# Entries of the stages of a two-block transformer: first tile sent ahead, hi products first, the second mixer's output projection begun before the last head's values

## The chip, the cores and the metric

One core of one Trainium2 chip runs the whole program. The metric is device time in microseconds (us) of one execution; the time of a kernel is the median of its runs.

## The reference

256 tokens of width 1024 go through two blocks of layers in float32. Every layer is a residual: h plus something of a normed h.

```python
# first block, x: (1, 256, 1024)
h = x + gla_mixer(rms_norm(x, attn_norm[0]), ...)           # 4 heads, chunked gated linear attention
h = h + swiglu(rms_norm(h, ffn_norm[0]), ...)               # 1024 -> 2816 -> 1024
kv = rms_norm(h, kv_norm) @ sb_w_kv                         # shared keys and values
h = h + stick_breaking_mixer(rms_norm(h, attn_norm[1]), k, v, ...)
h = h + moe_swiglu(rms_norm(h, ffn_norm[1]), ...)           # top 2 of 8 experts, 1024 -> 3584 -> 1024
x = rms_norm(h, final_norm)
# second block
h = rms(x, norm_mix_g)
x = x + mixer(h, ...)   # 8 softmax heads with decay, 4 mLSTM heads, 4 HGRN2 heads, then @ w_out
h = rms(x, norm_ffn_g)
u = causal_dwconv(h @ w_up, conv_w) + conv_b                # 3 taps
x = x + (silu(gate) * up) @ w_down                          # gate, up = split(u)
```

In the second mixer the three groups of heads are normed per head; the mLSTM part is multiplied by sigmoid(b_o) and the HGRN2 part by silu(c_g) before `@ w_out`.

## The kernel before

Tokens lie on the partitions in two tiles of 128 (`TT` = 2). h, the residual, stays on the chip for the whole run, and all weights stream in from memory in pieces of 128 x 2048 numbers (1 MB). TensorE (PE) multiplies in a reduced float32 form, so each product is made of three: every weight piece is split in a rounded high half `wh` (ScalarE, ACT; lines 441 and 1056) and the remainder `wl` (VectorE, DVE; lines 448 and 1592; for some pieces GpSimd, POOL). Activations are split alike into `xTh` (ACT, line 869) and `xTl` (DVE, line 1271). `mm3` (lines 2030 to 2034) issues hi x hi, hi x lo and lo x hi for one k of 8.

Each engine has its own program, written out by hand in the order in which its instructions run; counters (semaphores) tie them together. `hi.upto(i)` on ACT and `lo.upto(i)` on DVE or POOL place the weight splits up to piece i at that point in the engine's order; `turn` and `take` give PE's outputs their banks.

The places that the change touches are the entries of stages. At an entry the outputs of a projection in PE's banks are added to h (DVE, `add_h` line 1358, line 1549 after the first FFN, line 1720 after the MoE), then comes the norm: the square with its sum (ACT, line 878), mean and inverse root (POOL, lines 731 and 741), scaling into `xn` (DVE, line 1288; 1286 with a gain row at n3), four transposes for each half of 512 columns of a tile (PE, `transposes`, line 2011), the copy out with the norm's gain (DVE `evac`, line 1345), then `split_x` on ACT and DVE. A tile has two halves, so a norm has four "quarters", numbered 2 * tile + half. The entries are named by their norms: n0 (kernel's start), n1 (first FFN, f1), n2 (keys and values) with q2 for the queries of the same rows, n3 (MoE), n4 (second mixer; two norms folded into one scaling), n5 (second FFN, f2). `keep` (line 2001) lets PE multiply the identity by itself, n times, into an unused bank; it shows as two records for each.

At n1 and n5 `ffn` (line 2228) runs the transposes of tile 0, 8 fillers, `first(0)` with the transposes of tile 1 inside, `first(1)`; each `first` multiplies one tile by the first gate and up piece. Then `turned` transposes the result of both tiles, `fm` goes on with the next piece, and `down` multiplies the first activations. In f2 the product passes a convolution of three taps (ACT, `last_tap`, line 975), silu (line 983) and a product on DVE (line 1542).

The MoE is followed by n4: the last expert's rows are scattered back by a matmul (line 2481), four adds (line 1720) put them to h, and lines 1728 to 1739 take h times the final norm's gain, the two mean squares of each tile and one scaling by both roots. PE runs 12 fillers, the transposes of tile 0, 7 fillers, those of tile 1, then piece `cig` for both tiles and 32 matmuls of 16 columns for the gate rows (line 2541), then `cqf`.

At the second mixer's end PE computes the mLSTM heads (`lstm_scores`, `lstm_values`, lines 2667 to 2677), each head's weights coming from DVE (`weighted`, line 1927), and transposes the first half of the mixed outputs between them; `out_proj("w2")` then multiplies quarter by quarter. Its second half waits for `o_done`: DVE's denominators (lines 1952 to 1956), the per-head norm (line 1919, roots from ACT) and the two gates (lines 1962 and 1969).

## Time and profile before

| what | value |
|---|---|
| median of 3 runs | 1807.79 us (1805.88 to 1810.42) |
| profiled execution | 1808.73 us, its span 1806.7 us |
| mean granted TensorE clock | 0.995 of full speed |
| busy share of the span | PE 98%, DVE 77%, ACT 63%, POOL 7% |

The span is what the profiler saw of the execution; some 2 us lie around it. Times in the rows are counted from the span's start. An engine's row of the timeline gives start, busy time, engine, line of the kernel, operation, output and inputs, count, and in brackets the time for which the engine stood idle before it with what released it. Matmuls overlap in their records: the distance of two starts is what one costs PE.

### The profile page before, as it was taken

What the parts mean: (1) busy time and instruction counts of PE and PEld (TensorE: products, weight loads), DVE (VectorE), ACT (ScalarE), POOL (GpSimd) and SP (SyncE); (2) the same over time, 40 slices, a digit from 0 to 9 for tenths busy, and PEclk for the clock granted to TensorE, in tenths of its full rate; (3) what the DMA queues carried; (4) which work ended last, traced back from release to release, by engine and by line L of the source; (5) the groups of instructions that cost most, each with busy time, mean ns of one, the idle gap of its engine ahead of it and who ended that gap; (6) DMA issues with size and microseconds to landing.
All of it is one profiled execution on the core that took longest, in us unless ns stands there. A gap on an engine that the chain in (4) does not pass through costs nothing.

```text
span 1806.7 us, 25543 instructions
## 1 busy us (share of the span) xinstructions
PE 1772.1 (98%) x9872; PEld 1534.6 (85%) x9872; DVE 1399.9 (77%) x1153; ACT 1137.0 (63%) x950; POOL 127.9 (7%) x137
## 2 busy tenths in 40 slices
PE   7999999999999999999999999999999999899999
PEld 6779999998888888888888888888888798789998
DVE  6566455646898989889889889898988879767775
ACT  6335444463677777777777777777777735736553
POOL 7000000000110000000000000000000008500000
PEclk9999999999999999999999999999999999999999
DMA  7445565541899999999999989999989844315561
GB/s 238 164 142 190 183 206 167 184 155 71 299 389 348 349 373 355 381 366 323 384 371 358 372 323 389 357 359 381 370 325 377 280 135 141 117 67 181 196 210 47
DMA packets 244500, 479.78 MB, mean 266 GB/s; under 512 B 11776, under 2 KB 80154, under 8 KB 244394
## 3 DMA queue, kind: packets, MB, share of 16 engines
q1 hardware_dynamic: 243385, 476.43, 73.8%
q10 hardware_dynamic: 1008, 1.84, 0.3%
q8 instruction: 79, 1.29, 0.3%
q14 instruction: 28, 0.22, 0.0%
HBM read 477.18 MB, written 1.05 MB: 265 GB/s over the span
## 4 chain that ended last, share of the span: by engine, by line
PE 89%; DVE 7%; ACT 2%; issue 1%; DMA 0%; POOL 0%; DVEq 0%; ACTq 0%; SPq 0%; POOLq 0%
PE bank L2032 28%; PE bank L2034 27%; PE bank L2033 27%; DVE wl L448 1%; PE bank L2443 1%; PE bank L2399 1%; DVE xT L1345 1%; DVE xTl L1271 0%; PE bank L2001 0%; PE bank L2011 0%; PE bank L2480 0%; PE bank L2481 0%; PE bank L2157 0%; DVE arena L1393 0%; DMA h<-in_x 0%
## 5 line engine op out<-in xcount | busy, mean ns | idle before, releaser
L1592 DVE TENSOR_TENSOR wl<-raw,wh 128x2048 fp32r<-128x2048 f32 x224 | 514.6, 2304 | 89.3 <-ACT wh L1056 88.2
L1056 ACT ACTIVATE wh<-raw 128x2048 fp32r<-128x2048 f32 x224 | 429.6, 1919 | 131.5 <-PE bank L2034 131.5
L2032 PE MATMUL bank<-wh,xTh 128*128 128x512 f32 (+1 forms) x1184 | 462.8, 391 | 7.3 <-DVE xTl L1271 3.8
L2034 PE MATMUL bank<-wh,xTl 128*128 128x512 f32 (+1 forms) x1184 | 455.5, 385 | 0.0
L2033 PE MATMUL bank<-wl,xTh 128*128 128x512 f32 (+1 forms) x1184 | 454.9, 384 | 0.0
L448 DVE TENSOR_TENSOR wl<-raw,wh 128x2048 fp32r<-128x2048 f32 x112 | 254.7, 2292 | 69.0 <-ACT wh L441 67.3
L2032 PE MATMUL bank<-xTh,wh 128*128 128x256 f32 x960 | 273.4, 285 | 0.4 <-issue 0.4
L2033 PE MATMUL bank<-xTl,wh 128*128 128x256 f32 x960 | 272.4, 284 | 0.0
L2034 PE MATMUL bank<-xTh,wl 128*128 128x256 f32 x960 | 272.3, 284 | 0.0
L2032 PEld LDWEIGHTS bank<-wh,xTh 128*128 128x128 f32 x1184 | 223.3, 189 | 51.2 <-issue 4.5
L2034 PEld LDWEIGHTS bank<-wh,xTl 128*128 128x128 f32 x1184 | 223.0, 188 | 45.0
L2033 PEld LDWEIGHTS bank<-wl,xTh 128*128 128x128 f32 x1184 | 223.4, 189 | 41.6
L1592 DVE TENSOR_TENSOR wl<-arena,wh 128x2048 fp32r<-128x2048 f32 x112 | 255.4, 2286 | 0.1
L1056 ACT ACTIVATE wh<-arena 128x2048 fp32r<-128x2048 f32 x112 | 215.2, 1922 | 50.3 <-PE bank L2034 50.0
L441 ACT ACTIVATE wh<-raw 128x2048 fp32r<-128x2048 f32 x116 | 219.5, 1912 | 40.6 <-PE bank L2034 32.6
L2032 PEld LDWEIGHTS bank<-xTh,wh 128*128 128x128 f32 x960 | 184.9, 193 | 2.5 <-issue 0.9
L2033 PEld LDWEIGHTS bank<-xTl,wh 128*128 128x128 f32 x960 | 184.9, 193 | 0.7
L2034 PEld LDWEIGHTS bank<-xTh,wl 128*128 128x128 f32 x960 | 184.9, 193 | 0.0
L2032 PE MATMUL bank<-wh,arena_r 128*128 128x512 f32 x448 | 175.1, 391 | 0.0
L2034 PE MATMUL bank<-wh,arena_r 128*128 128x512 f32 x448 | 174.4, 389 | 0.0
L2033 PE MATMUL bank<-wl,arena_r 128*128 128x512 f32 x448 | 174.3, 389 | 0.0
L2034 PEld LDWEIGHTS bank<-wh,arena_r 128*128 128x128 f32 x448 | 84.1, 188 | 17.6
(398 smaller groups left out, 1788.1 us busy)
## 6 DMA issues: line engine op xcount, KB each, us to landing
raw<-in_moe_w_up SPq DMA_DIRECT2D x112, 1024.0 KB, 7.4
arena<-in_moe_w_gate SPq DMA_DIRECT2D x96, 1024.0 KB, 7.2
raw<-in_moe_w_down SPq DMA_DIRECT2D x96, 1024.0 KB, 7.1
raw<-in_w_up SPq DMA_DIRECT2D x22, 1024.0 KB, 5.6
raw<-in_moe_w_gate SPq DMA_DIRECT2D x16, 1024.0 KB, 8.0
arena<-in_moe_w_down SPq DMA_DIRECT2D x16, 1024.0 KB, 7.8
raw<-in_gla_w_in SPq DMA_DIRECT2D x12, 1024.0 KB, 8.0
raw<-in_w_in SPq DMA_DIRECT2D x12, 1024.0 KB, 5.9
```

Of the source, the lines that this page charges most:

```text
L441: nc.scalar.activation(wh[:, i % NW, :], raw[:, i % NR, :], ACT.Copy).then_inc(hi_ready[ph], 1)
L448: V.tensor_tensor(wl[:, i % NW, :], raw[:, i % NR, :], wh[:, i % NW, :].bitcast(F32), ALU.subtract).then_inc(lo_of[i][0], 1)
L1056: V.activation(wh[:, s, :], src, ACT.Copy).then_inc(sg("hi_moe"), 1)
L1345: ins = V.tensor_tensor(dst[:, 4 * half:4 * half + 4, t * P:(t + 1) * P], ps, gains.unsqueeze(2).to_broadcast([P, 4, P]), ALU.mult)
L1592: V.tensor_tensor(wl[:, s, :], moe_raw(c)[0], wh[:, s, :].bitcast(F32), ALU.subtract).then_inc(lo_moe, 1)
L2032: T.matmul(o, xh, yh, start=first, stop=False)
L2033: T.matmul(o, xh, yl, start=False, stop=False)
L2034: return T.matmul(o, xl, yh, start=False, stop=last)
L2399: ins = T.matmul(bank[b][:, k * S:(k + 1) * S], part[:, t, ks], oh2[:, t, :], start=(t == 0 and part is xnh), stop=(t == TT - 1 and part i ...
L2443: ins = T.transpose(bank[4][:, k * P:(k + 1) * P], eact[:, n % 2, k * P:(k + 1) * P], ident[:, :])
```

## The change

Ten edits in one, all at the entries:

- `xn` is scaled in two halves of 512 columns, and PE's transposes wait for their half alone.
- Where a fresh input meets its first weights (`first`, `fm(..., fresh)`, the new `tm_first`, and every part of `out_proj`), PE issues the 8 products that need only `xTh` of a half, then waits for `xTl` and issues the other 4.
- n1 and n5: the transposes of tile 0 stand inside the last part of the output projection, after 6 of its 12 matmuls; the 8 fillers go. On DVE one of three weight splits moves behind the adds of tile 0. `turned` runs after 9 matmuls of the next piece instead of 24.
- n2: tile 0 goes through PE first, tile 1's transposes stand inside the first projection; fillers 6 and 7 become 4 and 4.
- q2: the 8 fillers go; ACT splits quarters ahead of its copies of values.
- MoE's last pass and n4: DVE adds, gains, squares (ACT) and scales tile 0 in halves ahead of tile 1; the last mean needs one small operation behind the last square; gate rows run between the matmuls of the second `cig` tile; fillers 12 and 7 become 12 and 4.
- Second mixer: 8 fillers ahead of the first head's values, the last head's values inside the first part of `out_proj`; denominators of both tiles together; HGRN2's root and gate on POOL; the mLSTM gate is multiplied by the values ahead of the root.
- f2: ACT's function table for silu is loaded during n5, and the taps of the first piece come ahead of the next weight splits.

```diff
-                    C(V.tensor_scalar(xn[:, t, :], h[:, t, :], rstd[:, t:t + 1], None, ALU.mult), "xn_ready")
+                    for half in range(2):
+                        hs = slice(half * 512, (half + 1) * 512)
...
+                            C(V.tensor_scalar(xn[:, t, hs], h[:, t, hs], rstd[:, t:t + 1], None, ALU.mult), "xn_ready")
...
                 if n in ("n1", "n5"):
+                    lo.upto(pos["f1" if n == "n1" else "f2", 0, "u"])
                     scale(0)
                     add(1, [0])
                     evac(n, dsts, None, order(False)[0:2])
+                    split_x(n, quarters(n), [0])
                     add(1, [1])
-                    split_x(n, quarters(n), [0, 1])
+                    split_x(n, quarters(n), [1])
                     scale(1)
...
-            last = add_h("wo", lambda: lo.upto(pos[("wo", 1), 1] + 2))
+            last = add_h("wo", lambda: lo.upto(pos["f1", 0, "g"]))
```

PE, the parts of an output projection, and the new pieces:

```diff
+            def ffn_tile(x, t):
+
+                n0 = n_xn[0]
+                n_xn[0] += 2
+                return lambda: transposes(x, lambda t, half: pe.wait_ge(sg("xn_ready"), n0 + half + 1), order(False)[2 * t:2 * t + 2])
...
+                    for k in range(4):
+                        if k == 3:
+                            amid()
+                        kk = 4 * half + k
+                        T.matmul(ps[:, :], xh[:, kk, ts], h_[:, k, :], start=(kk == 0), stop=False)
+                        T.matmul(ps[:, :], xh[:, kk, ts], l_[:, k, :], start=False, stop=False)
+                    if nm == "w2" and (c, t, half) == (0, 0, 0):
+                        lstm_values(BH - 1)
+                    for i in ((2 * half, 2 * half + 1) if nm == "swo" else (2 * half + t,)):
+                        x_low(x, (i,))
                     for k in range(4):
                         kk = 4 * half + k
-                        ins = mm3(ps[:, :], xh[:, kk, ts], xl[:, kk, ts], h_[:, k, :], l_[:, k, :], kk == 0, kk == KD - 1)
+                        ins = T.matmul(ps[:, :], xl[:, kk, ts], h_[:, k, :], start=False, stop=(kk == KD - 1))
...
                 for t in range(TT):
-                    x_low(x, (2 + t,) if nm != "swo" else (2, 3))
                     for c in range(2):
-                        part(c, t, 1)
+                        part(c, t, 1, late if c and t else lambda: None)
...
-                transposes(x, x_in, order(False)[0:2])
-                keep((f, "tm", 0), 8)
-                first(0, lambda: transposes(x, x_in, order(False)[2:4]))
+                first(0, ffn_tile(x, 1))
                 first(1)
```

The MoE's last pass on DVE, and PE behind it:

```diff
+                    y_low(0)
+                    if last:
+                        add_expert(0, 0)
+                        y_low(1)
...
+                        with_gain(0, 0)
+                        add_expert(0, 1)
...
+                        with_gain(0, 1)
+                        return
...
+            first_means(0, 3)
+            last_mean(0, 4)
+            add_last(0)
             scale_both(0)
...
-            norm("n4", {(0, 0): 12, (1, 0): 7})
-            x_low("n4", (0, 1))
-            tm(("cig",), [0])
-            x_low("n4", (2, 3))
-            tm(("cig",), [1])
+            keep(("n4", 0, 0), 12)
+            norm("n4", order(False)[0:2])
+            keep(("n4", 1, 0), 4)
...
+            tm_first(("cig",), "n4", 1, second_tile, gate_rows)
```

The second mixer's end (POOL, DVE, PE):

```diff
+            G(V.tensor_tensor(o4, o4, rstd[:, 16:16 + TT * CH].rearrange("p (t g) -> p t g", t=TT).unsqueeze(3)
+                              .to_broadcast([P, TT, CH, HD]), ALU.mult))
+            G(V.tensor_tensor(o_c, o_c, cg, ALU.mult), "o_gated")
...
-            scaled(o_c, 16, CH)
-            dve.wait_ge(sg("cg_act"), 1)
-            C(V.tensor_tensor(o_c, o_c, cg, ALU.mult))
+            dve.wait_ge(sg("gates"), 1)
+            C(V.tensor_tensor(bog, bog, o_b, ALU.mult))
...
+            for _ in range(8):
+                T.matmul(bo[0][:, 0:P], ident[:, :], ident[:, :], start=True, stop=True)
             lstm_values(0)
             keep(("yy", 0, 0), 4)
             transposes("yy", lambda t, half: pe.wait_ge(sg("o_a"), 1), order(True)[0:2])
-            for hd in range(1, BH):
-                lstm_values(hd)
+            lstm_values(1)
+            lstm_values(2)
```

How the order moves at three of these places. First DVE at n1, from the weight splits ahead of the adds (lines 448, then 449) to the second tile's scaling. Before:

```order
L448 TENSOR_TENSOR wl<-raw,wh 128x2048 x3
L1358 TENSOR_TENSOR h<-h,bank 128x512 x2
L1288 TENSOR_SCALAR xn<-h,rstd 128x1024
L1358 TENSOR_TENSOR h<-h,bank 128x512
L1345 TENSOR_TENSOR xT<-bank,vT 128x4x128 x2
L1358 TENSOR_TENSOR h<-h,bank 128x512
L1271 TENSOR_TENSOR xTl<-xT,xTh 128x4x128 x2
L1288 TENSOR_SCALAR xn<-h,rstd 128x1024
```

Now:

```order
L449 TENSOR_TENSOR wl<-raw,wh 128x2048 x2
L1407 TENSOR_TENSOR h<-h,bank 128x512 x2
L449 TENSOR_TENSOR wl<-raw,wh 128x2048
L1324 TENSOR_SCALAR xn<-h,rstd 128x512 x2
L1407 TENSOR_TENSOR h<-h,bank 128x512
L1394 TENSOR_TENSOR xT<-bank,vT 128x4x128 x2
L1303 TENSOR_TENSOR xTl<-xT,xTh 128x4x128
L1407 TENSOR_TENSOR h<-h,bank 128x512
L1303 TENSOR_TENSOR xTl<-xT,xTh 128x4x128
L1324 TENSOR_SCALAR xn<-h,rstd 128x512 x2
```

The third weight split stands behind the two adds of tile 0, the scaling is in halves, and the first low half (1271, now 1303) comes ahead of tile 1's second add (1358, now 1407).

Second, DVE behind the MoE (h plus the expert's rows, line 1720, now 1769 and 1822; gain, line 1728, now 1793; means; scaling, line 1739, now behind the last row shown). Before, from the last of four adds:

```order
L1720 TENSOR_TENSOR h<-h,bank 128x512
L1728 TENSOR_TENSOR xn<-h,arena 128x1024
L1727 REGISTER_ALU
L1728 TENSOR_TENSOR xn<-h,arena 128x1024
L1733 TENSOR_SCALAR ms<-ssq 128x1
L1734 TENSOR_SCALAR ms<-ssq 128x1
L1735 SCALAR_TENSOR_TENSOR ms<-ms 128x1
L1739 TENSOR_SCALAR xn<-xn,rstd 128x1024
```

Now, from the first half's gain of tile 0:

```order
L1793 TENSOR_TENSOR xn<-h,arena 128x512
L1767 REGISTER_ALU
L1769 TENSOR_TENSOR h<-h,bank 128x512
L1793 TENSOR_TENSOR xn<-h,arena 128x512
L1801 TENSOR_SCALAR ms<-ssq 128x1
L1802 SCALAR_TENSOR_TENSOR ms<-ssq,ms 128x1
L1803 TENSOR_SCALAR ms<-ssq 128x1
L1804 SCALAR_TENSOR_TENSOR ms<-ms 128x1
L1810 SCALAR_TENSOR_TENSOR ms<-ssq,ms 128x1
L1822 TENSOR_TENSOR h<-h,bank 128x512
```

Tile 0's means come before any add of tile 1's, and one of five small operations (line 1810) waits for the last square.

Third, PE where the output projection begins (2675 to 2677, now 2835 to 2837: a head's values). Before, the last two heads and the first products:

```order
L2675 MATMUL bank<-arena 128x65
L2676 MATMUL bank<-arena 128x65
L2677 MATMUL bank<-arena 128x65
L2675 MATMUL bank<-arena 128x65
L2676 MATMUL bank<-arena 128x65
L2677 MATMUL bank<-arena 128x65
L2032 MATMUL bank<-wh,xTh 128x512
L2033 MATMUL bank<-wl,xTh 128x512
L2034 MATMUL bank<-wh,xTl 128x512
```

Now, behind head 2's values:

```order
L2218 MATMUL bank<-wh,xTh 128x512
L2219 MATMUL bank<-wl,xTh 128x512
L2218 MATMUL bank<-wh,xTh 128x512
L2219 MATMUL bank<-wl,xTh 128x512
L2218 MATMUL bank<-wh,xTh 128x512
L2219 MATMUL bank<-wl,xTh 128x512
L2218 MATMUL bank<-wh,xTh 128x512
L2219 MATMUL bank<-wl,xTh 128x512
L2835 MATMUL bank<-arena 128x65
L2836 MATMUL bank<-arena 128x65
L2837 MATMUL bank<-arena 128x65
L2226 MATMUL bank<-wh,xTl 128x512 x4
```

Eight high products stand ahead of the last head's values and four low ones behind them.

## Rows read from the trace of the kernel before

**Rows 1.** Page, part 1: busy time, share of the span, instructions of each engine

```profile
PE 1772.1 (98%) x9872; PEld 1534.6 (85%) x9872; DVE 1399.9 (77%) x1153; ACT 1137.0 (63%) x950; POOL 127.9 (7%) x137
```

**Rows 2.** Page, part 4: the chain that ended last, share by engine

```profile
PE 89%; DVE 7%; ACT 2%; issue 1%; DMA 0%; POOL 0%; DVEq 0%; ACTq 0%; SPq 0%; POOLq 0%
```

**Rows 3.** Timeline of PE, n1: start, us, engine line op out<-in xcount [idle<-releaser]

```profile
125.08 0.39 PE L2034 MATMUL bank<-wh,xTl 128*128 128x512 f32 x1
125.83 1.09 PE L2011 MATMUL bank<-ident,xn 128*128 128x128 f32 x8 [0.36 <-DVE xn L1288]
126.76 1.95 PE L2001 MATMUL bank<-ident 128*128 128x128 f32 x16
129.61 0.36 PE L2032 MATMUL bank<-wh,xTh 128*128 128x256 f32 x1 [0.90 <-DVE xTl L1271]
...
137.06 0.35 PE L2032 MATMUL bank<-wh,xTh 128*128 128x256 f32 x1 [0.60 <-DVE xTl L1271]
...
142.88 0.28 PE L2032 MATMUL bank<-xTh,wh 128*128 128x256 f32 x1
```

**Rows 4.** Timeline of DVE at n1

```profile
114.67 6.70 DVE L448 TENSOR_TENSOR wl<-raw,wh 128x2048 fp32r<-128x2048 f32 x3
...
125.02 0.75 DVE L1288 TENSOR_SCALAR xn<-h,rstd 128x1024 f32<-128x1024 f32 x1 [2.34 <-POOL rstd L741]
```

**Rows 5.** Timeline of ACT and PE at n2

```profile
320.07 1.06 ACT L878 ACTIVATE xn<-h 128x1024 f32<-128x1024 f32 x1 [1.59 <-DVE h L1549]
...
325.32 0.47 PE L2032 MATMUL bank<-wh,xTh 128*128 128x512 f32 x1 [0.41 <-DVE xTl L1271]
```

**Rows 6.** Timeline of ACT and PE at q2

```profile
371.15 1.29 ACT L869 ACTIVATE xTh<-arena 128x512 fp32r<-128x512 f32 x2
...
372.61 0.36 PE L2032 MATMUL bank<-xTh,wh 128*128 128x256 f32 x1 [0.40 <-issue]
```

**Rows 7.** Timeline of DVE at n3

```profile
445.25 1.28 DVE L1286 SCALAR_TENSOR_TENSOR xn<-h,rstd,rs_home 128x1024 f32<-128x1024 f32 x1 [0.90 <-POOL rstd L741]
```

**Rows 8.** Timeline of DVE and PE at the MoE's tail and n4

```profile
1437.46 2.47 DVE L1720 TENSOR_TENSOR h<-h,bank 128x512 f32<-128x512 f32 x4
...
1449.28 0.47 PE L2032 MATMUL bank<-wh,xTh 128*128 128x512 f32 x1 [0.41 <-DVE xTl L1271]
...
1460.28 3.64 PE L2541 MATMUL bank<-ws,xT 128*128 128x16 f32 x32
```

**Rows 9.** Windows: us, PE PEld DVE ACT POOL busy (x), PEclk, DMA share, GB/s

```profile
1463.00:1468.00 5.00, 5.00 (x32) 5.00 (x32) 0.86 (x5) 1.25 (x1) 1.17 (x1) 0.66 0.35 107
1580.00:1587.00 7.00, 6.59 (x19) 5.48 (x20) 5.60 (x17) 3.93 (x6) 0.00 (x0) 0.51 0.01 2
```

**Rows 10.** Timeline of PE and DVE at w2

```profile
1574.51 0.41 PE L2675 MATMUL bank<-arena 128*128 128x65 f32 x2 [1.70 <-DVE arena L1927]
...
1580.41 0.69 PE L2675 MATMUL bank<-arena 128*128 128x65 f32 x2 [1.16 <-DVE arena L1927]
...
1588.02 0.69 DVE L1969 TENSOR_TENSOR xn<-xn,arena 128x512 f32<-128x512 f32 x1
...
1592.42 1.03 PE L2011 MATMUL bank<-ident,xn 128*128 128x128 f32 x8
```

**Rows 11.** Timeline of PE at n5 and the second FFN

```profile
1606.94 1.03 PE L2011 MATMUL bank<-ident,xn 128*128 128x128 f32 x8
...
1623.92 0.28 PE L2032 MATMUL bank<-xTh,wh 128*128 128x256 f32 x1
...
1638.20 0.50 PE L2032 MATMUL bank<-wh,acth 128*128 128x512 f32 x1 [1.73 <-DVE actl L1542]
```

**Rows 12.** Timeline of DVE and POOL, two-input operations

```profile
1490.74 1.09 DVE L1371 TENSOR_TENSOR arena<-arena 128x256 f32<-128x256 f32 x1
...
1500.49 0.42 DVE L1371 TENSOR_TENSOR arena<-arena 128x256 f32<-128x256 f32 x1
...
366.43 2.66 POOL L748 TENSOR_TENSOR xTl<-arena,xTh 128x512 fp32r<-128x512 f32 x2 [44.23 <-ACT xTh L869]
```

More of the change, by code:

```diff
@@ L1544, in ffn, with last @@
                 lo.upto(min(pos[f, NJ1 - 1, "d"] + 2, len(pieces) - 1))
-                def last(t):
-                    for half in range(2):
+                def last(t, some=range(2)):
+                    for half in some:
                         hs = h[:, t, half * 512:(half + 1) * 512]
@@ L1707, in experts, with y_low @@
                                                 xTh[:, ks, :].bitcast(F32), ALU.subtract).then_inc(sg("moe_xl"), 1)
-                    for half in range(2):
+                    def y_low(half):
                         hs = slice(half * 512, (half + 1) * 512)
@@ L1743, in _, with add_last @@
-            both_means(1)
-            ssqs[0] += 2 * TT
-            tile_first("n4", [(xT, "norm_mix_g_2", 0)], lambda: scale_both(1))
+                for half in range(2):
+                    hs = slice(half * 512, (half + 1) * 512)
+                    C(V.tensor_scalar(xn[:, t, hs], xn[:, t, hs], rstd[:, 2 * t + 1:2 * t + 2], None, ALU.mult), "xn_ready")
+            def add_last(half):
+                dve.wait_ge(sg("moe_scfull"), more * 8 + (8 * NPAIR - 2 + 2 * half))
+                hs = h[:, 1, half * 512:(half + 1) * 512]
+                V.tensor_tensor(hs, hs, bank[4 + 2 * half][:, :], ALU.add).then_inc(sg("moe_h"), 1)
+                dve.wait_ge(sg("moe_h"), more * 8 + (8 * NPAIR + half))
@@ L1747, in _ @@
+            scale_both(1)
+            evac("n4", n4_to, None, order(False)[2:4])
+            split_x("n4", quarters("n4"), [2, 3])
+            ssqs[0] += 4 * TT
             for t in range(TT):
@@ L2001, in keep, with transposes @@
                     T.matmul(ps[:, 0:P], ident[:, :], ident[:, :], start=True, stop=True)
-            def transposes(n, ready, parts=order(False), idle={}):
+            def transposes(n, ready, parts=order(False)):
                 for t, half in parts:
-                    if (t, half) in idle:
-                        keep((n, t, half), idle[t, half])
                     ready(t, half)
@@ L2023, in x_low, with norm @@
                     pe.wait_ge(*xl_at[nm, i])
-            def norm(n, idle={}):
+            def norm(n, parts=order(False)):
                 n0 = n_xn[0]
-                n_xn[0] += TT
-                transposes(n, lambda t, half: pe.wait_ge(sg("xn_ready"), n0 + t + 1), idle=idle)
+                n_xn[0] += len(parts)
+                transposes(n, lambda t, half: pe.wait_ge(sg("xn_ready"), n0 + 2 * (t - parts[0][0]) + half + 1), parts)
             def mm3(o, xh, xl, yh, yl, first, last):
@@ L2065, in tm, with out_proj, part @@
                     done(ins, nm + (t,))
-            def out_proj(nm, between={}):
-                def part(c, t, half):
+            def out_proj(nm, between={}, late=lambda: None):
+                def part(c, t, half, amid=lambda: None):
                     lab, i = (nm, c, t), pos[(nm, c), half]
@@ L2366, in _ @@
                     logits(0)
-                transposes("n3", lambda t, half: pe.wait_ge(sg("xn_ready"), n_xn[0] - TT + t + 1), order(False)[2 * t:2 * t + 2])
+                norm("n3", order(False)[2 * t:2 * t + 2])
                 keep("pos", 6)
```

269 lines of the change are left out of this document (185 added, 84 removed).

## The prediction

> **What bounds the kernel now.** The page's busy line comes first: TensorE (PE) is busy 98% of the span [rows 1], and by the chain of waits PE holds 89% of what ended last, VectorE (DVE) 7%, ScalarE (ACT) 2% [rows 2]. So nothing off PE matters unless PE waits for it, and nothing on PE goes away: no weight matmul is removed. What can go is time in which PE idles, runs filler matmuls (line 2001, identity by identity) or runs at half clock. All three sit at the entries, where one stage's output must be added to h, normed, transposed, split and only then multiplied. The next view is therefore PE's timeline at each entry: the reader looks at the bracket behind a row (idle time and its releaser) and at the line-2001 rows. Then DVE's and ACT's timelines there say what PE waited for, and the view by windows says what clock was granted.
>
> The sum is made on the profiled execution, 1808.73 us; the median of the three runs is 1807.79, 0.94 lower, so I take 0.94 off at the end. A measurement of this kernel can tell about 0.3%, 5.4 us, from no change.
>
> **First FFN's entry (n1).** The last matmul of the output projection is issued at 125.08, transposes follow at 125.83 after 0.36 idle, then 16 filler records, and the first FFN matmul starts at 129.61 after another 0.90; the second tile's starts at 137.06 after 0.60; the next weight piece starts at 142.88 [rows 3]. The second tile's 48 matmuls take 137.06 to 142.88, so a 128x256 matmul costs PE 0.121 us; a 128x512 one costs 0.229, by cig's 48 from 1449.28 to 1460.28 [rows 8]. From the projection's end (125.08 + 0.23 = 125.31) to 142.88 PE needs 96 x 0.121 = 11.6 and twice 8 transposes at 0.93 (125.83 to the fillers at 126.76): 13.4 us. It takes 17.6. The rest, **4.2 us**, is fillers and waits. The change puts the first tile's transposes inside the last part of the output projection, six matmuls (1.4 us) before its end; copying a quarter out (0.69, a DVE op of that size in rows 10) and rounding it (0.65, half of ACT's 1.29 in rows 6) come to 1.34, so those six just cover them. Hi products come first: 8 matmuls (0.97 us) cover the low half's 0.69. Is the scaled row there in time? Before, three weight splits in a row (6.70 us from 114.67) kept DVE from the adds until 121.4; behind the adds DVE waited 2.34 us for the norm's square and root, and scaled at 125.02 [rows 4]. With one split (a third of the 6.70, 2.2) moved behind the adds, scaling could come at 122.8 to 123.0 and its halves end near 123.4 and 123.9; PE arrives with the transposes at 123.9 (125.31 - 6 x 0.229), so it waits for nothing or a few tenths. The split moved back is due near 129; the next piece's low half comes at about 138.2 and PE wants it at 138.6, the tightest point here. I take the whole 4.2. Bounds: 0 (same waits inside the projection, which also hold its last six matmuls) and 4.2.
>
> **KV entry (n2).** PE now starts the projections at 325.32 [rows 5]. The change sends the first tile to PE first, but ACT's order still squares the second tile (320.07, 1.06 us) before it rounds the first, so the rounded input comes at about 324.0; PE starts near there, and the hi-first order then leaves 0.5 us to win. Filler matmuls fall from 13 to 8, so about 2.1 us of idle stand there: a half-clock spell would cost up to 1.7 (by the price at n4 below). Bounds -1.2 and +0.5; I take 0, nearer to the upper end less the risk.
>
> **Query entry (q2).** PE fills for about 2.1 us to 372.61 (8 filler matmuls, about 1.9 us as in rows 3, and 0.40 idle less the last one's drain) because ACT does a value copy first and rounds two quarters (1.29) at 371.15, and DVE takes the low halves after that [rows 6]. Rounding is moved ahead of a value copy (0.6, the size of one rounding) and PE needs only the first hi quarters: start near 371.3, **1.3 us**. Bounds 0 and 2.1.
>
> **MoE entry (n3).** The one scaling of 1.28 us [rows 7] comes in two halves, transposes start a half (0.64) earlier, and the copies behind follow: **0.8**. Bounds 0.3 and 0.9. At the kernel's first norm halving costs about 0.1 by one more DVE op's start.
>
> **MoE tail and n4.** DVE does four adds (2.47 us from 1437.46), then gains, means and scaling; the first cig matmul starts at 1449.28, the gate rows (32 small matmuls, 3.64 us) at 1460.28, and the next pieces at about 1463.8 [rows 8]. The change does tile 0 alone: two adds, half gains and half squares, and tile 0 no longer stands behind tile 1's adds and gains. From its last add, near 1438.9, come a half gain (0.6), a half square (0.7), a small op with POOL's root (0.9), a half scaling (0.5) and some 0.6 for four changes of engine: 1442.2 to 1442.3, and by copy and rounding the first cig matmul near 1444.5. Behind it PE needs 48 x 0.23 = 10.9, 0.9 of transposes and 3.6 of gate rows, now set between the cig matmuls; I add 0.9 for the second quarter, since on ACT a square of tile 1 (half of 1.06 and its readout) stands ahead of that rounding, and 0.3 for small ones: end near 1461.1 instead of 1463.8, 2.7 us. Around 1463 to 1468 the granted clock was 0.66 [rows 9], so a part of that stretch ran at 1.2 GHz instead of 2.4; PE had just run the gate rows, 16 columns each. Lost there: 5 x (1 - 0.66) = 1.7 us. With wide matmuls between the gate rows I take 1.5 of it. Together **4.2**; bounds 0 and 5. The level stretch behind hangs on DVE and ACT, whose chain starts from these pieces, so it shifts with them.
>
> **Second mixer's output (w2).** PE idles 1.70 us at 1574.51 for DVE's weighting and 1.16 at 1580.41 for the last head's; the second transposes are at 1592.42 [rows 10], and the granted clock over 1580 to 1587 was 0.51 [rows 9]. Eight filler matmuls now fill the 1.70, and the last head's values go into the first part of the projection behind its eight hi matmuls. PE ends head 2 at about 1579.1 (the 1.16 idle begins at 1579.25) and starts the projection there; three parts (36 x 0.227 = 8.2) plus the last head (0.7) take it to 1588.0 at full clock, 4.4 to 4.5 us earlier than 1592.42. It needs o_done by then. Now DVE's last multiply (1588.02, 0.69) ends at 1588.7 [rows 10]; one of two operations behind the root goes and the denominators are taken for both tiles at once (three of eight small ones fewer), so 1587.0. POOL takes two two-input gate operations; its nearest rows are 2.66 for two [rows 12], 1575.8 to 1578.6 by my order, long before they are needed. **4.5**; bounds 0 (half clock stays and o_done late) and 5.
>
> **Second FFN's entry (n5).** It is n1 once more, without the 0.36 wait: from 1606.94 to the next piece at 1623.92 [rows 11] it takes 17.0 and needs the same 13.4; of the 3.6 I take **3.5**. Its tightest point: the weight low half at 1615.5 for PE at 1615.9. Behind it PE waits 1.73 us (1.9 start to start) at 1638.20 for the first product of the convolved FFN [rows 11], in whose chain ACT loads a function table. The load moves into the norm, the turned rows come after 9 instead of 24 matmuls (1.8 us earlier): the product is ready about 1.6 us before PE, **1.9**. Bounds 0 and 1.9.
>
> Sum: -0.1 + 4.2 + 0 + 1.3 + 0.8 + 4.2 + 4.5 + 3.5 + 1.9 = **20.3 us**; 1808.73 - 20.3 - 0.94 = 1787.5.
>
> **Weighed against a rule.** Where POOL and DVE overlapped, both were slow: DVE's two-input op took 1.09 us at 1490.74 and 0.42 at 1500.49 [rows 12]. The gates put on POOL could slow DVE so. In their 2.8 us DVE's ops read PSUM and one SBUF operand, but if POOL starts late, the low split that comes at about 1579.1 falls in them, the last head's weights come 0.8 us later, and PE with them: sum 19.5. The Trainium skill, page "SBUF — State Buffer", section "SBUF: two separate sides", says a DVE op with two SBUF inputs and a GpSimd op that reads SBUF hold a shared pair of ports exclusively, the other blocked for the whole instruction. By that rule the collision is only this one; the 1.09 agrees.
>
> **Rivals.**
> 1. The waits come back elsewhere (0.18): the pieces that I find tight (scaled half against the last projection part at n1 and n5, weight low halves at 138 and 1615, tile 1's square on ACT at n4) are late. For it: rooms of 0.4 to 0.9 us on hand-made timelines. Against: each chain has one step fewer than before. Half of the sum then goes, 10 us: 1797.6.
> 2. The collision of POOL and DVE (0.06): by the row that took 2.6 times as long, up to 1 us for each of three ops around 1579, and o_done late with them: 1788 to 1791.
> 3. The change doesn't do what it says (0.04): as at n2, where one engine's order undoes another's. If the same holds at n1, n4 and n5 only q2, n3 and w2 are left, 6.6 us: 1801.2; with w2's clock still half, 1803.5, no difference.
> 4. Slower (0.02): the half clock. PE loses 5 to 8 filler matmuls at each of n1, n2, q2 and n5; ahead of the half clock at 1580 it had idled 1.70 and 1.16 us [rows 9, 10]. Each us at half costs 0.5 us. The whole sum is eaten from 41 us more at half, and a loss can be measured from 52; spells of 14 us behind each of the four entries, 56 in all, give 1787.5 + 28 = 1815.5. Against: after n1's transposes PE now has no gap to fall in. The Trainium skill, page "TensorE: Matmul & The Clock Gate", says in its Part 1 that an idle PE is throttled to 1.2 GHz, which speaks against taking fillers out; rows 9 agree on the level.
>
> **How the numbers follow.** My forecast, 1783 to 1793, has 0.70. The range takes in rival 1's and ends at 1800; below, 1782 stands for a half-clock spell less and n2's upper bound. Faster by over 0.3% (below 1802.4) are forecast, rivals 1 and 2 and part of 3, 0.95; within it 0.03; slower 0.02.
>
> **What would show it.** Right: no line-2001 rows and no gap over 0.4 us between the projection's end and the next FFN piece at n1 and n5, 13.4 us between; clock 1.0 over w2's first 7 us; the second transposes of w2 near 1588 less what was won before (11 us), so 1577; f2's first product without a wait; cig's first matmul 8 us behind the last MoE matmul or less. Wrong: a wait for the scaled row inside the last projection part, a wait for wl at the second weight piece, half clock behind n2 or q2.

## The result and the profile after

The changed kernel takes 1798.42 us (median of five runs, 1796.67 to 1800.57); the kernel before, beside it, 1807.65. The ratio is 0.9945, 95% interval 0.9934 to 0.9956: 9.2 us less, where 20.3 were forecast. It is faster by over 0.3%, and the time lies near the top of the range, where rival 1 (1797.6) put it.

The profiled execution took 1796.67 us, the fastest of the five, so the two traces show 12.1 us of difference and the medians 9.2. The page of the changed kernel, busy shares and the chain that ended last, against [rows 1, 2]:

```profile
PE 1762.8 (98%) x9824; PEld 1523.3 (85%) x9824; DVE 1402.1 (78%) x1166; ACT 1138.7 (63%) x958; POOL 131.4 (7%) x139
...
PE 90%; DVE 6%; ACT 1%; issue 1%; POOL 0%; DMA 0%; ACTq 0%; DVEq 0%; SPq 0%; POOLq 0%
```

PE is busy 9.3 us less, which is fillers and half clock, and the share of DVE in the chain fell by a point. PE is still the bound. Since no weight matmul went, the difference can be followed from one start on PE to the next. All numbers are starts of PE's rows in the two profiles:

| stretch on PE | before | change | won | forecast |
|---|---|---|---|---|
| first GLA piece to f1's second weight piece (n1) | 124.45 | 121.45 | 3.0 | 4.2 |
| f1's first down product to the keys (n2) | 181.05 | 182.73 | -1.7 | 0 |
| last values to the queries (q2) | 13.25 | 11.93 | 1.3 | 1.3 |
| first router product to the MoE (n3) | 17.10 | 15.31 | 1.8 | 0.8 |
| MoE, to its last scatter matmul | 976.81 | 978.38 | -1.6 | 0 |
| last scatter matmul to `cqf` (n4) | 25.36 | 26.15 | -0.8 | 2.7 |
| `cqf` to the first mLSTM values | 110.74 | 109.27 | 1.5 | 1.5 |
| first mLSTM values to f2's second piece (w2, n5) | 49.41 | 42.49 | 6.9 | 8.0 |
| f2's second piece to its first down product | 14.27 | 12.38 | 1.9 | 1.9 |
| all else (start, between, end) | | | -0.2 | -0.1 |

q2 and f2 came out as reckoned, and so did w2 up to its second transposes (4.5 of the 6.9 us). n1 and n5, n2 and n4 did not. At n1 the timeline of PE in the changed kernel answers to [rows 3]:

```profile
124.65 1.18 PE L2105 MATMUL bank<-ident,xn 128*128 128x128 f32 x8 [0.31 <-DVE xn L1324]
...
127.43 0.36 PE L2395 MATMUL bank<-wh,xTh 128*128 128x256 f32 x1 [0.22 <-ACT xTh L878]
...
140.15 0.28 PE L2126 MATMUL bank<-xTh,wh 128*128 128x256 f32 x1
```

The fillers are gone, but PE now waits for the scaled row inside the projection, and again for the rounded quarter behind it. DVE and POOL there answer to [rows 4]:

```profile
121.09 2.29 DVE L449 TENSOR_TENSOR wl<-raw,wh 128x2048 fp32r<-128x2048 f32 x1
124.11 1.01 DVE L1324 TENSOR_SCALAR xn<-h,rstd 128x512 f32<-128x512 f32 x2 [0.72 <-POOL rstd L742]
...
122.46 0.97 POOL L741 TENSOR_SCALAR ms<-ssq 128x1 f32<-128x1 f32 x1 [36.10 <-ACT xn L887]
123.52 0.55 POOL L742 TENSOR_TENSOR rstd<-ms,cst 128x1 f32<-128x1 f32 x1
```

POOL's mean of one column takes 0.97 us and ends when DVE's weight split has ended (121.09 + 2.29 = 123.38). In the kernel before, where DVE stood idle at that moment, the same operation took 0.19, by POOL's timeline there:

```profile
124.09 0.19 POOL L740 TENSOR_SCALAR ms<-ssq 128x1 f32<-128x1 f32 x1 [37.97 <-ACT xn L878]
```

So from the end of the adds (121.06) to the scaling it is 3.05 us, where [rows 4] had 2.34. The trace of the kernel before had shown the like elsewhere: beside a weight split of DVE, and two operations with two inputs behind it, POOL's line 846 took 3.13 us, and 0.93 for almost the same columns when they were over:

```profile
1498.28 2.29 DVE L448 TENSOR_TENSOR wl<-raw,wh 128x2048 fp32r<-128x2048 f32 x1
1500.49 0.42 DVE L1371 TENSOR_TENSOR arena<-arena 128x256 f32<-128x256 f32 x1
1500.94 0.50 DVE L1372 TENSOR_TENSOR arena<-arena 128x256 f32<-128x256 f32 x1
...
1498.50 3.13 POOL L846 TENSOR_SCALAR arena<-arena,vT 128x255 f32<-128x255 f32 x1
...
1502.55 0.93 POOL L846 TENSOR_SCALAR arena<-arena,vT 128x254 f32<-128x254 f32 x1
```

At n2 and n4 the rows are these, ACT and PE of the changed kernel against [rows 5, 8]:

```profile
319.65 1.06 ACT L887 ACTIVATE xn<-h 128x1024 f32<-128x1024 f32 x1 [3.92 <-DVE h L1598]
...
321.26 1.29 ACT L878 ACTIVATE xTh<-xT 128x512 fp32r<-128x512 f32 x2 [0.46 <-ACT xn L887]
...
1435.84 0.40 PE L2626 MATMUL bank<-actl,arena_r 128*128 128x512 f32 x1
...
1444.20 0.56 PE L2176 MATMUL bank<-wh,xTh 128*128 128x512 f32 x1 [2.34 <-DVE h L1822]
...
1453.63 0.47 PE L2176 MATMUL bank<-wh,xTh 128*128 128x512 f32 x1 [0.43 <-ACT xTh L878]
...
1461.98 0.27 PE L2126 MATMUL bank<-xTh,wh 128*128 128x256 f32 x1
```

At n2 the square stands ahead of the rounding, as forecast, and PE starts at 322.04 after 2.9 us without work. At n4 cig starts 8.36 us behind the last MoE matmul instead of 10.87, yet the reason is not a norm: PE waits for an add to h (line 1822). The clock by windows of the changed kernel, against [rows 9]:

```profile
321.00:326.00 5.00, 3.96 (x12) 3.21 (x13) 2.36 (x4) 1.26 (x2) 0.70 (x2) 0.66 0.35 108
444.00:449.00 5.00, 5.00 (x45) 4.84 (x45) 2.65 (x8) 2.35 (x2) 0.00 (x0) 1.00 0.00 0
1444.00:1449.00 5.00, 4.80 (x14) 3.85 (x15) 3.00 (x10) 2.07 (x5) 0.71 (x1) 0.66 0.01 2
1575.00:1582.00 7.00, 7.00 (x37) 5.98 (x38) 5.75 (x14) 4.54 (x6) 0.00 (x0) 1.00 0.00 1
```

The half clock left w2 and the stretch behind `cqf`, as forecast, and also n3; but it now falls at n2 and at cig, after PE has idled there. A stretch at half clock is called a spell below.

### The profile page after: what moved, and what is told of

Same layout as the page of the kernel before. It is cut to its first block, busy times and chain, and to the rows that moved or that the text cites. A ratio compares the mean times of both kernels' runs of the same rounds, so it can differ in the third digit from the quotient of the medians.

```text
span 1794.5 us, 25496 instructions
## 1 busy us (share of the span) xinstructions
PE 1762.8 (98%) x9824; PEld 1523.3 (85%) x9824; DVE 1402.1 (78%) x1166; ACT 1138.7 (63%) x958; POOL 131.4 (7%) x139
## 4 chain that ended last, share of the span: by engine, by line
PE 90%; DVE 6%; ACT 1%; issue 1%; POOL 0%; DMA 0%; ACTq 0%; DVEq 0%; SPq 0%; POOLq 0%
PE bank L2126 26%; PE bank L2128 26%; PE bank L2127 26%; PE bank L2588 1%; DVE wl L449 1%; PE bank L2218 1%; PE bank L2226 1%; PE bank L2219 1%; PE bank L2544 1%; PE bank L2176 1%; DVE xT L1394 1%; PE bank L2177 0%; PE bank L2395 0%; PE bank L2183 0%; PE bank L2396 0%
## 5 line engine op out<-in xcount | busy, mean ns | idle before, releaser
L2126 PE MATMUL bank<-wh,xTh 128*128 128x512 f32 x1008 | 399.5, 396 | 3.1 <-DVE wl L449 2.4
L2128 PE MATMUL bank<-wh,xTl 128*128 128x512 f32 x1008 | 393.4, 390 | 0.0
L2127 PE MATMUL bank<-wl,xTh 128*128 128x512 f32 x1008 | 392.5, 389 | 0.0
L2126 PE MATMUL bank<-xTh,wh 128*128 128x256 f32 x944 | 268.0, 284 | 0.0
L2128 PE MATMUL bank<-xTh,wl 128*128 128x256 f32 x944 | 267.1, 283 | 0.0
L2127 PE MATMUL bank<-xTl,wh 128*128 128x256 f32 x944 | 267.1, 283 | 0.0
L2126 PEld LDWEIGHTS bank<-wh,xTh 128*128 128x128 f32 x1008 | 189.4, 188 | 41.4 <-DVE wl L449 2.8
L2128 PEld LDWEIGHTS bank<-wh,xTl 128*128 128x128 f32 x1008 | 189.2, 188 | 40.6
L2127 PEld LDWEIGHTS bank<-wl,xTh 128*128 128x128 f32 x1008 | 189.6, 188 | 37.7
L2126 PEld LDWEIGHTS bank<-xTh,wh 128*128 128x128 f32 x944 | 181.1, 192 | 1.8 <-issue 0.5
```

The source lines that it names most:

```text
L2126: T.matmul(o, xh, yh, start=first, stop=False)
L2127: T.matmul(o, xh, yl, start=False, stop=False)
L2128: return T.matmul(o, xl, yh, start=False, stop=last)
```

## The experiments

Twelve kernels were run. `again` is the changed kernel and `before_again` the kernel before; the others are the changed kernel with one edit, `n4_wait` with two, `best` with three repairs. Seven were executed once (1792.6 to 1800.1 us, `before_again` 1808.8); which spells fall in one execution weighs more there than the edit, so of these only the steps on PE are compared.

**The change and the kernel before, each a second time.** No edit.

> The changed kernel itself, a second time. Its first profile has half-clock spells of 3.4 us at 14.3, 321.5 and 1444.5 us and a MoE whose wide matmuls take 227.5 ns each where the kernel before shows 227.1 (1.5 us over the MoE). Theory A (both belong to the program): the spells stand at the same three places and the MoE, from the end of the first expert's scatter near 580 to the last one's near 1433.1, again takes 853.1 us. Theory B (both belong to the run): spells move or vanish, and the MoE's length comes out anywhere between 851.7 and 853.1.

> The kernel before, a second profile. Theory A (a spell at half clock belongs to its place): 446.8, 1464.0 and 1580.0 (6.8 us) again, so the 2.4 us that w2 lost to the clock were the kernel's to win. Theory B (spells come and go between runs): at least one of the three is missing or elsewhere, and the MoE takes 854.7 or 856.0 us, whichever.

`again` took 1797.2 us (median of 4; ratio 0.9935, 0.9919 to 0.9952). Its profile has the clock of these windows:

```profile
321.00:326.00 5.00, 3.63 (x9) 2.93 (x10) 2.36 (x4) 1.40 (x4) 0.74 (x2) 0.66 0.30 108
445.00:450.00 5.00, 5.00 (x32) 5.00 (x31) 1.56 (x4) 1.07 (x1) 0.00 (x0) 0.66 0.00 0
1445.00:1450.00 5.00, 5.00 (x16) 3.96 (x16) 2.89 (x9) 1.82 (x5) 0.73 (x2) 0.66 0.02 5
```

Spells fell at n2 and cig again, and at n3, which had kept full clock in the first profile; one that the first profile has at 14.3 us is gone, and another stands at 49.2. At n3 the step to the MoE took 16.91 us instead of 15.31: with the clock alike, n3's edit won 17.10 - 16.91 = 0.2 us, and 1.6 of its 1.8 was one spell of 3.4 us that did not fall in that execution. The MoE took 854.67 us from its first to its last scatter in `again` and 856.02 in the first profile, 854.66 in the kernel before: its 1.4 us belong to the execution (theory B). The kernel before, on the other hand, repeated itself to 0.1 us, spells and all:

```profile
446.00:451.00 5.00, 4.83 (x30) 4.74 (x30) 2.13 (x5) 1.94 (x2) 0.00 (x0) 0.66 0.00 0
1463.00:1468.00 5.00, 5.00 (x31) 5.00 (x31) 0.86 (x5) 1.29 (x1) 1.17 (x1) 0.66 0.38 119
1580.00:1587.00 7.00, 6.58 (x19) 5.43 (x20) 5.60 (x17) 3.93 (x6) 0.00 (x0) 0.51 0.01 2
```

**n2: the rounding ahead of the second square.** On ACT:

```diff
-            norm(lambda t: [("f1", "acc", t, 0), ("f1", "acc", t, 1)])
+            norm(lambda t: [("f1", "acc", t, 0), ("f1", "acc", t, 1)], tiles=[0])
+            split_x(quarters("n2")[0:1], written="kv_x")
+            norm(lambda t: [("f1", "acc", t, 0), ("f1", "acc", t, 1)], tiles=[1])
+            split_x(quarters("n2")[1:4], written="kv_x", at=1)
...
-            split_x(quarters("n2"), written="kv_x")
```

> At n2 the changed kernel's PE starts its first projection at 322.04, 5.8 us behind the last FFN matmul, after 2.9 us without work, and runs at half clock from 321.5 to 324.9. Theory A: ACT squares tile 1 (1.25 us) ahead of rounding tile 0, and that order holds PE. With ACT rounding quarter 0 first, then the square of tile 1, PE starts near 319.6, and the end of n2's projections comes 1 to 2 us earlier, 3.5 if the half clock does not fall there. Theory B: the second tile's transposes, now wanted 2.4 us earlier, take the wait over, and less than 0.7 us is won.

1791.75 us (ratio 0.9909, 0.9893 to 0.9926). ACT and PE there:

```profile
318.87 0.63 ACT L878 ACTIVATE xTh<-xT 128x512 fp32r<-128x512 f32 x1 [3.17 <-DVE xT L1396]
319.62 1.06 ACT L887 ACTIVATE xn<-h 128x1024 f32<-128x1024 f32 x1
...
319.65 0.47 PE L2178 MATMUL bank<-wh,xTh 128*128 128x512 f32 x1 [0.25 <-ACT xTh L878]
```

PE starts 2.36 us earlier. The projections then take 12.37 instead of 11.89 (a profile of the change's n2 without a spell), so 1.9 us are won, and no spell fell: theory A. Of the change's n2, 1.3 to 1.6 us (13.22 to 13.49 against 11.89) is the half clock and 1.9 the order on ACT. The median lies 5.4 us under that of `again`, more than this step: the profile of `again` has four spells before its last 10 us, this one none, and three of the four stand where this edit touches nothing. Why they went is open.

**n4: the wait split in two, with and without ACT's order.** `n4_bank` has the first two pieces of this diff, `n4_wait` all three:

```diff
-            pe.wait_ge(sg("moe_h"), more * 8 + (8 * NPAIR + 1))
-            rtm = take("rtm")
+            pe.wait_ge(sg("moe_h"), more * 8 + 8 * NPAIR)
+            rtm = [None]
...
                 norm("n4", order(False)[2:4])
+                pe.wait_ge(sg("moe_h"), more * 8 + (8 * NPAIR + 1))
+                rtm[0] = take("rtm")
...
+            split_x(quarters("n4")[1:2])
             square_h(1, 1)
-            split_x(quarters("n4")[1:2])
```

> At n4 the changed kernel's PE idles 2.34 us and starts cig at 1444.20, released by the last add to h. Theory A: it waits for that add only because one wait in front of cig covers two banks; cig's own bank is free an add earlier, the rounded quarter is there at 1442.0. With the wait split in two and ACT rounding quarter 1 ahead of the last square, cig starts 2.1 us earlier against the last MoE matmul (6.1 us behind it instead of 8.2), and cqf starts 2 to 4 us earlier (4 if the half-clock spell at 1444.5 goes too). Theory B: the rounded quarter, the low half or the clock is the bound, and cqf starts within 1 us of where it does now.

> The changed kernel with n4's wait split in two as in the repair before, but ACT's order as in the change (quarter 1 rounded behind the last square). Theory A: the wait alone carries the start: cig again starts 6.3 us behind the last MoE matmul instead of 8.36, PE then waits near 0.7 us for quarter 1, and since tile 1's norm is the bound behind it, cqf comes as with both edits, 22.9 us behind the last MoE matmul (24.5 if the half clock falls in it). Theory B: ACT's order is the bound, and cqf comes 24.5 or more behind it at full clock, as in the change.

In `n4_wait` cig starts when its first quarter is rounded:

```profile
1436.47 0.40 PE L2626 MATMUL bank<-actl,arena_r 128*128 128x512 f32 x1
...
1442.75 0.47 PE L2176 MATMUL bank<-wh,xTh 128*128 128x512 f32 x1 [0.25 <-ACT xTh L878]
```

That is 6.28 us behind the last MoE matmul instead of 8.36, and what I had forecast (cig at 1444.5, the last MoE matmul of the kernel before at 1438.41: 6.1): theory A for the start. From the last scatter matmul to `cqf` it takes 22.90 us; the change took 26.15 with a spell, and 24.56 in the profile of `wl_chunks`, which has none. So the 2 to 4 us that theory A had for `cqf` are 1.7 at equal clock. `n4_bank` took 6.28 + 17.37 = 23.65. Of the 1.7 us the wait is worth 0.9 and ACT's order 0.75: neither theory of the second text holds alone. The median of `n4_wait`, 1795.5 (ratio 0.9934, 0.9917 to 0.995), cannot be told from `again`.

**n1 and n5: is it the weight split?** First the moved split cut in four, then in halves.

```diff
-                V.tensor_tensor(wl[:, i % NW, :], raw[:, i % NR, :], wh[:, i % NW, :].bitcast(F32),
-                                ALU.subtract).then_inc(lo_of[i][0], 1)
+                n = 4 if i in (pos["f1", 0, "u"], pos["f2", 0, "u"]) else 1
+                for c in range(n):
+                    cs = slice(c * PIECE // n, (c + 1) * PIECE // n)
+                    ins = V.tensor_tensor(wl[:, i % NW, cs], raw[:, i % NR, cs], wh[:, i % NW, cs].bitcast(F32),
+                                          ALU.subtract)
+                ins.then_inc(lo_of[i][0], 1)
```

> At n1 and n5 one weight split on DVE (2.29 us, two inputs in on-chip memory) now stands between the adds of tile 0 and its scaling, and POOL's mean there takes 0.97 us where it took 0.19 before. Theory A: the two exclude each other while one instruction lasts. With the split cut into four instructions of 512 columns POOL gets in between two of them: its mean lasts under 0.7 us, the scaling comes 0.3 to 0.6 us earlier than 3.05 us behind the adds, PE's wait ahead of the transposes (0.47 over its pace at 124.65, 0.49 at 1598.3) shrinks alike, in all 0.5 to 1 us. Theory B: POOL's mean is long for another reason (its first operation after 36 us of rest, its operand): it stays at 0.97 and the scaling moves by less than 0.1, later if anything by the three more instruction starts.

DVE and POOL of `wl_chunks`:

```profile
119.74 2.50 DVE L452 TENSOR_TENSOR wl<-raw,wh 128x512 fp32r<-128x512 f32 x4
122.68 1.01 DVE L1328 TENSOR_SCALAR xn<-h,rstd 128x512 f32<-128x512 f32 x2 [0.45 <-POOL rstd L746]
...
121.11 0.58 POOL L745 TENSOR_SCALAR ms<-ssq 128x1 f32<-128x1 f32 x1 [36.11 <-ACT xn L891]
121.77 0.88 POOL L746 TENSOR_TENSOR rstd<-ms,cst 128x1 f32<-128x1 f32 x1
```

The mean got in after one piece (0.58 instead of 0.97), but then the root was held by the next (0.88 instead of 0.55), and four pieces take 0.21 longer than one. The scaling came 2.98 us behind the adds instead of 3.05: the mechanism is theory A's, the gain theory B's. Its median of 1793.13 (ratio 0.9927, 0.9907 to 0.9947) is no gain of this edit: its profile happens to have no half-clock spell before 1787 us. Then in halves, one left in place, the other ahead of tile 1's scaling (`lo.half(i, j)` splits half j of piece i):

```diff
-                    lo.upto(pos["f1" if n == "n1" else "f2", 0, "u"])
+                    lo.half(pos["f1" if n == "n1" else "f2", 0, "u"], 0)
                     scale(0)
...
                     split_x(n, quarters(n), [1])
+                    lo.half(pos["f1" if n == "n1" else "f2", 0, "u"], 1)
                     scale(1)
```

> At n1 and n5 the weight split that stands between the adds and the scaling is cut in two: the first half (1.15 us) stays, the second stands ahead of tile 1's scaling, where DVE idled 1.64 us. Cut into four it let POOL's mean in after 0.58 us but then held its root for 0.88, and nothing was won (scaling 2.98 us behind the adds instead of 3.05). Theory A (DVE's and POOL's operations exclude each other): with nothing of DVE running when the square ends, the mean takes 0.19 and the root 0.55 as before the change, the scaling comes 2.3 to 2.4 us behind the adds, and PE's step from the previous entry to the first FFN matmul is 0.5 to 0.7 us shorter at n1 and at n5; PE may give back up to 0.4 for the second half of the split. Theory B: the square's end or PE is the bound, and the step shrinks by less than 0.2.

DVE, POOL and PE of `wl_halves`:

```profile
121.31 1.23 DVE L458 TENSOR_TENSOR wl<-raw,wh 128x1024 fp32r<-128x1024 f32 x1
123.55 1.01 DVE L1336 TENSOR_SCALAR xn<-h,rstd 128x512 f32<-128x512 f32 x2 [1.01 <-POOL rstd L754]
...
122.68 0.19 POOL L753 TENSOR_SCALAR ms<-ssq 128x1 f32<-128x1 f32 x1 [36.13 <-ACT xn L899]
122.96 0.55 POOL L754 TENSOR_TENSOR rstd<-ms,cst 128x1 f32<-128x1 f32 x1
129.67 0.61 POOL L753 TENSOR_SCALAR ms<-ssq 128x1 f32<-128x1 f32 x1 [6.16 <-ACT xn L899]
...
130.28 0.39 PE L2408 MATMUL bank<-wh,xTh 128*128 128x256 f32 x1 [0.31 <-DVE wl L458]
```

With DVE's split over by 122.54, POOL's mean and root take 0.19 and 0.55, and the scaling comes 2.27 us behind the adds (121.28 to 123.55). PE's step to the first FFN matmul falls by 0.71 at n1 (108.73 to 108.02) and 0.76 at n5 (25.41 to 24.65). And where the second half now meets tile 1's mean, that one takes 0.61. That is theory A; it also speaks against POOL's rest as the cause, as 36.13 us of rest lie ahead of the 0.19. But PE gives 0.6 back as it waits for the second half, so up to the first down product only 0.1 is left at n1 and 0.2 at n5; `best` below takes that wait apart.

**n1 and n5: the place of the transposes.**

```diff
-                     ffn_tile("n1", 0))
...
+                ffn_tile(x, 0)()
+                keep((f, "tm", 0), 8)
                 first(0, ffn_tile(x, 1))
```

> The changed kernel with tile 0's transposes at n1 and n5 back behind the output projection, with the eight filler matmuls behind them as before; DVE's and ACT's new order stays. Theory A: moving the transposes in is worth the six matmuls that cover the copy and the rounding (1.4 us) less the waits that now stand inside (0.5 and 0.4): the first FFN matmul comes 0.5 to 1.0 us later than in the changed kernel at each of n1 and n5. Theory B: the new order on DVE and ACT carries the gain and the place of the transposes nothing: within 0.2. Theory C: the whole 2.2 us that n1 won up to the first FFN matmul is the transposes' place: 2 us later.

The first FFN matmul comes 0.71 us later at n1 (109.44 for 108.73) and 0.66 at n5 (26.07 for 25.41): theory A by its number. But the edit brings the fillers back too, and PE starts the FFN right behind the last of them:

```profile
125.34 1.36 ACT L878 ACTIVATE xTh<-xT 128x512 fp32r<-128x512 f32 x2 [4.73 <-DVE xT L1394]
...
124.72 1.95 PE L2097 MATMUL bank<-ident 128*128 128x128 f32 x16
126.43 0.36 PE L2394 MATMUL bank<-wh,xTh 128*128 128x256 f32 x1
```

That is 1.09 us behind the start of the rounding, where the changed kernel takes 0.77 (126.66 to 127.43). So of the 0.7 about 0.3 is by estimate the fillers' and 0.4 the place of the transposes. What else makes up n1's 3.0 us, the new order on DVE and ACT or hi products first, was not taken apart.

**w2: fillers, the last head, the gates.** `w2_nofill` leaves out the eight fillers ahead of the first head's values; `w2_lstm` has `lstm_values(3)` back behind `lstm_values(2)`; `gates_dve` this, with the wait for `o_gated` gone:

```diff
-            G(V.tensor_tensor(o4, o4, rstd[:, 16:16 + TT * CH].rearrange("p (t g) -> p t g", t=TT).unsqueeze(3)
-                              .to_broadcast([P, TT, CH, HD]), ALU.mult))
-            G(V.tensor_tensor(o_c, o_c, cg, ALU.mult), "o_gated")
...
+            scaled(o_c, 16, CH)
+            dve.wait_ge(sg("cg_act"), 1)
+            C(V.tensor_tensor(o_c, o_c, cg, ALU.mult))
```

> The changed kernel without the eight filler matmuls ahead of the first head's values at w2; nothing else is moved. Theory A: the fillers only keep the clock up: the first head's values start at the same distance, the clock falls to half behind the 1.7 us gap as in the kernel before (6.8 us there), and the way from the first head's values to the first FFN matmul of n5 takes 1.5 to 3.5 us more than 29.8. Theory B: what gave w2 its full clock is that the last head's wait went; the way takes 29.8 as now.

> The changed kernel with the last head's values back ahead of the output projection (the fillers stay). Theory A: PE waits about 1.2 us for DVE's weights there as before, the projection begins about 2 us later after the first head's values (6.3 to 6.6 instead of 4.43) and, with the last head no longer inside it, takes 0.6 us less to n5's first FFN matmul: 1.2 to 1.6 us lost in all at full clock. Theory B: with the fillers ahead the weights come no later than PE, and under 0.5 us is lost.

> The changed kernel with HGRN2's root and gate back on DVE (two operations of 0.69 us between the mLSTM values and the gate's product) instead of POOL. Theory A, mine: o_done comes 1.4 us later, near 1585.1 on the changed kernel's scale where PE wants it at 1584.69, so PE waits 0.4 to 0.8 us for the second transposes of w2, no more; POOL was worth that. Theory B: DVE ran slower beside POOL's two operations, and without them the last head's weights come earlier, so that PE loses less than 0.2.

Without the fillers the clock over 1569 to 1574 is 0.66:

```profile
1569.00:1574.00 5.00, 4.36 (x25) 4.39 (x25) 3.37 (x6) 2.73 (x6) 2.31 (x2) 0.66 0.01 2
```

From the first head's values to the projection it takes 6.01 us instead of 4.43, the rest of the way as now: 1.6 us, theory A at its lower end. With the last head's values ahead, PE of `w2_lstm` waits as it did before, and then runs at half pace (0.43 from start to start):

```profile
1577.58 0.43 PE L2833 MATMUL bank<-arena 128*128 128x65 f32 x2 [1.16 <-DVE arena L2023]
...
1578.75 0.63 PE L2219 MATMUL bank<-wl,xTh 128*128 128x512 f32 x1
1579.18 0.63 PE L2218 MATMUL bank<-wh,xTh 128*128 128x512 f32 x1
```

6.48 us to the projection, as theory A has it, then 26.30 where it had 24.8: 2.9 us lost in all, since the clock fell too. With the gates on DVE PE waits 0.36 for them,

```profile
1582.53 1.09 PE L2100 MATMUL bank<-ident,xn 128*128 128x128 f32 x8 [0.36 <-DVE xn L2058]
```

and the way from the projection to n5's first matmul takes 26.00 instead of 25.41: 0.6 us, theory A. DVE's operations beside POOL's two gates took 0.56 and 0.69 us in the changed kernel, as they do here without them.

**Three repairs together.** `n4_wait`, `n2_order` and `wl_halves`, with PE waiting for each half of the split by itself.

> The changed kernel with three repairs together: n2's rounding ahead of the square of tile 1, n4's split wait and ACT order, and at n1 and n5 the weight split in two halves, of which PE waits for each by itself. By the single runs (against the changed kernel, steps without a half-clock spell): n2 1.9, n4 1.7, n1 and n5 0.7 each: 5.0 us less. Theory A (they add up): the span comes near 1779 to 1783, the median 1786 to 1792 falls to 1783 to 1787, clearly under the change's 1798. Theory B (the half clock is set off by something else than the idle time at the entries, so spells come back where they like): the steps shrink but the median stays above 1789.

1790.31 us (median of 4, 1788.72 to 1793.6), ratio 0.9903, 0.9887 to 0.992: 18 us less than the kernel before and the fastest version of the study. By steps the repairs add up: against `wl_chunks`, whose profile has no spell, n1 and n5 are 0.7 each shorter, n2 1.9, n4 1.7. The forecast of 1783 to 1787 was missed, and neither theory holds whole: the steps add up, yet the median stays above 1789. In its profile the first GLA piece starts at 19.26 us (17.32 in `wl_chunks`), before any of the edits, and a spell falls at n3. By time alone it can't be told from `n2_order`.

## Why the prediction was wrong

The direction was right. Between the two traces 8.2 us are missing from the forecast: 3.5 at n4, 1.7 at n2, 1.2 at n1, 1.1 at w2 and n5 and 1.6 in the MoE, less 1.0 that n3 gave beyond it; 2.8 more lie between the profiled executions and the medians. Right were q2 (1.3 for 1.3), the clock behind `cqf` (1.5), f2 (1.89 for 1.9) and most of w2: the second transposes come 17.9 us behind the first mLSTM values in [rows 10] and 13.4 now, 4.5 as forecast, of which fillers, the last head's new place and the gates show 1.6, 2.9 (clock and wait) and 0.6 when undone singly; these overlap, so they needn't sum. Rival 1, the waits that come back elsewhere, names the mechanism in part: of its tight pieces the scaled half at n1 and n5 and tile 1's square at n4 were late, the weight low halves weren't, and n4's wait and n2's spell were not among them. These waits come to some 4 us of its 10; that its 1797.6 was met is luck. Of the signs named, the wait for the scaled row and the half clock behind n2 came. The steps that failed:

- **n1 and n5: "with one split moved behind the adds, scaling could come at 122.8 to 123.0".** It came at 124.11, 1.1 to 1.3 us later. Of this 0.7 is POOL's mean, which the split held up (3.05 us behind the adds instead of 2.34); 0.27 is the later start of the first GLA piece (18.70, not 18.43), and the second add waited 0.38 for PE, which I had left out. I had weighed the collision of DVE and POOL, but only for the gates on POOL; it fell on POOL's norm. The Trainium skill, page "SBUF — State Buffer", section "SBUF: two separate sides", says that a DVE operation with two inputs there and a GpSimd operation that reads it exclude each other for a whole instruction; the trace agrees (0.97 beside the split, 0.58 beside quarters of it, 0.19 alone), and the gates, for which I named it, collided with nothing that PE waited for. Worth 0.7 us at each entry, by `wl_halves`; the rest of the miss (0.5 at n1) is the rounded quarter (0.22 idle), slower first matmuls, and 0.1 of the 4.2 that was a slip: 11.6 and two times 0.93 are 13.5, not 13.4. In [rows 12] I took the 0.42 at 1500.49 for DVE without POOL; POOL's 3.13 us ran across it, and it was POOL that was late.
- **n4: "the first cig matmul near 1444.5".** The norm's chain came out as reckoned, but PE's wait for the last add, which the change keeps from the kernel before, still stood ahead of cig, and I had not listed it. Wait and ACT's order cost 1.7 us of the 2.7 by `n4_wait`, and the spell in cig the 1.6 below.
- **The clock: "with wide matmuls between the gate rows I take 1.5 of it".** The spell behind `cqf` did go, but one fell in cig, 1.6 us, behind the 2.34 us wait; the two cancel in this profile.
- **n2: 0.** It lost 1.7. I had named the spell (bound -1.2, up to 1.7) and took the value nearer the upper end; the spell came in five of the ten profiles that keep the change's n2, for 1.3 us of the 1.7. The other 0.4 is lost without one: I had PE 1.3 us earlier (324.0 for 325.32), but it starts 6.01 us behind the last FFN matmul instead of 6.55, as the rounding waits for ACT's square and that for an add that DVE now makes behind tile 0's scaling; and the projections, with tile 1's transposes inside, take 11.89 instead of 11.00.
- **n3: 0.8.** 0.2 at equal clock; the halves of the scaling are shorter, but two of them take 1.54 instead of 1.28, and the second router product starts right behind the fillers, which stayed.

The MoE's 1.6 us and 2.8 us between the profiled executions and the medians (12.1 against 9.2) are not the change's: they come and go between executions of one kernel. The edits at q2 and f2 and the denominators at w2 were not undone one by one; their gains are read from the two traces alone.

## What to carry to other kernels

An operation moved into another engine's idle time is free only if it holds up no third engine that works in that time: list what POOL does there, not only what the moved work's own engine does. One wait that covers two buffers costs the later one; where work is sent ahead, split the wait along with it. A filler taken out ahead of a wait that stays can cost more than the filler did, so take waits out first.

## What was not expected of the hardware

- A POOL operation on one column (0.19 us) took 0.97, 0.58 or 0.61 us, by what was left of DVE's two-input instruction beside it, not by its own size.
- Half-clock spells at one and the same place come and go between executions: at n3 in 7 of the 12 profiles with the change's n3 (the step to the MoE 16.9 us with one, 15.3 without), at cig in 5 of 9 with the change's wait (17.8 against 16.2) and in none of the three with the wait split in two; at n2 in none of the two with the new order. The kernel before showed the same spells in both of its profiles. What decides it in a given execution stays open.
- The MoE's stretch takes 854.7 or 856.0 us, whatever the edit (eight and six of fourteen profiles); in the kernel before its wide matmuls follow each other every 227.1 ns on the mean, in the first profile of the change every 227.4. The cause was not tried.
